# Hybrid encoder layer: scores of branch B on both row halves of TensorE, and new orders of loads, first steps of A and value products

### What is the reference?

```python
def reference(...):                      # SEQ = 512, D = 1024, one layer, float32
    n = rms_norm(h, norm1_g) * (1 + scale1) + shift1
    z = n @ w_in                         # all inputs of the branches A, B, C and the gates
    h = h + gate1 * hybrid_mixer(n, ...)
    n = rms_norm(h, norm2_g) * (1 + scale2) + shift2
    return h + gate2 * peer_ffn(n, ...)  # 8 heads x 16 experts, gathered from a table of 16384 rows
def stick_breaking_attention(q, k, v):   # branch B: 8 heads of 64
    q, k = rms_norm(q, q_gain), rms_norm(k, k_gain)
    z = einsum('bqhd,bshd->bhqs', q, k) * 64 ** -0.5
    log_beta, log_keep = log_sigmoid(z), where(strict, log_sigmoid(-z), 0)
    later = cumsum(log_keep, reverse) - log_keep
    return einsum('bhqs,bshd->bqhd', where(strict, exp(log_beta + later), 0), v)
```

### What does the change do?

1. Keys and queries of heads 2 to 7 (tokens 128 to 511) are copied by four DMAs, issued by ScalarE in step 17 of A, into the other row half (`kb_crossed`, `qb_crossed`). Of the four score matmuls of such a head, key tiles 1 and 3 use the copies, so that consecutive matmuls use different row halves.
2. Value products of heads 0 to 5 go in pairs at steps 3, 5 and 7, alternating between the two heads (whose outputs lie in different column halves), ahead of the gate product; heads 6 and 7 stay single. Four `beta` buffers in place of three, one `spb` in place of two.
3. The rest of the constants and the small weights load after the weights of projection 0, and only the small projection waits for them. Projection 7 uses slot 0 and not 1; the merge weights change slots with it.
4. `rest_sum(3)` follows the norm's factors (`stat_r`). The last three of the eight gain products of B's queries and keys come in A's steps 0 and 1. In A's step 1 the projection comes before the transposes.

```diff
-        stream += [("proj", proj, 1 + proj % 2 if proj < 7 else 1)] + [("mod2", k, 0) for k in mods]
+        stream += [("proj", proj, 1 + proj % 2 if proj < 7 else 0)] + [("mod2", k, 0) for k in mods]
-    merges = [("merge", i, i % (NSLOT - 1)) for i in range(3 * len(GROUPS))]
+    merges = [("merge", i, (i + 1) % (NSLOT - 1)) for i in range(3 * len(GROUPS))]
...
-        spb = [area("x", B_COLS * i, B_COLS) for i in range(2)]
+        spb = area("x", 0, B_COLS)
-        beta = [area("qa", B_COLS, B_COLS), area("qa", 2 * B_COLS, B_COLS), area("pen", 0, B_COLS)]
+        beta = [area("x", B_COLS, B_COLS), area("qa", B_COLS, B_COLS), area("qa", 2 * B_COLS, B_COLS), area("pen", 0, B_COLS)]
+        crossed = area("ya", 2 * T, 3 * 4 * T).rearrange("p (c w) -> p c w", c=3)
+        kb_crossed, qb_crossed = crossed[:, :, 0:3 * P], crossed[:, :, 3 * P:6 * P]
...
+                if (kind, i) == ("proj", 0):
                     sp.dma_start(area("const", C_RESET, C_END - C_RESET), cst[:, C_RESET:C_END]).then_inc(ld_small, 16)
...
-            pe.wait_ge(ld_small, 4 * 16)
...
                     elif kind == "s":
+                        pe.wait_ge(ld_small, 4 * 16)
...
+                if it == 1:
+                    project(job_after(it))
                 if 1 <= it <= NA:
...
-                if job_after(it) is not None:
+                if it > 1 and job_after(it) is not None:
                     project(job_after(it))
...
+            def values_b(heads):
+                pe.wait_ge(s["a_exp"], heads[-1] + 1)
+                if heads[0] == 0:
+                    pe.wait_ge(s["proj_out"], NJ)
+                elif heads[0] % 2 == 0:
+                    pe.wait_ge(s["yb_out"], heads[0] // 2)
+                for st in range(TT):
+                    for h in heads:
+                        r = HD * (h % 2)
+                        mm = pe.matmul(bank(6, T - P * st, P * st, r, r + HD), vb[:, st, HD * h:HD * (h + 1)],
+                                       beta[h % 4][:, B_OFF[st]:B_OFF[st] + T - P * st],
+                                       start=(st == 0), stop=(st == TT - 1), skip_group_check=True)
+                        if st == TT - 1:
+                            mm.then_inc(s["yb_done"], 1)
...
+                    if it == 2:
+                        pe.wait_ge(s["ka_twice"], 5 * 16)
                     for st in range(TT):
                         n = T - P * st
+                        key, query = kb[r:r + HD, it // 2, P * st:P * (st + 1)], qb[r:r + HD, it // 2, P * st:T]
+                        if it >= 2 and st % 2 == 1:
+                            o = HD - r
+                            key = kb_crossed[o:o + HD, it // 2 - 1, P * (st - 1):P * st]
+                            query = qb_crossed[o:o + HD, it // 2 - 1, P * (st - 1):T - P]
+                        mm = pe.matmul(ps[:, B_OFF[st]:B_OFF[st] + n], key, query, start=True, stop=True)
...
+                if it < HB and it % 2 == 1 and it >= 3:
+                    values_b((it - 3, it - 2))
                 if it < HB:
                     gate_product(it)
-                if it >= 2:
...
+                else:
+                    values_b((it - 2,))
...
+                    for lo, hi in ((0, HD), (HD, 0)):
+                        act.dma_start(kb_crossed[hi:hi + HD], kb[lo:lo + HD, 1:4, P:T]).then_inc(s["ka_twice"], 16)
+                        act.dma_start(qb_crossed[hi:hi + HD], qb[lo:lo + HD, 1:4, P:T]).then_inc(s["ka_twice"], 16)
...
-            rest_sum(3)
             dve.wait_ge(s["stat_rt"], 1)
             for at in both:
                 ins = inverse_root(st_r[at], st_rt[at], st_var[at], st_t[at])
             ins.then_inc(s["stat_r"], 1)
+            rest_sum(3)
...
-            for t in range(8):
+            def normed_b(t):
...
+            for t in range(5):
+                normed_b(t)
...
+                for t in {0: (5, 6), 1: (7,)}.get(it, ()):
+                    normed_b(t)
```

More of the change, by code:

```diff
@@ L854, in _ @@
                         pe.wait_ge(s["zb_min"], it)
+                    if it == 2:
+                        pe.wait_ge(s["ka_twice"], 5 * 16)
                     for st in range(TT):
                         n = T - P * st
-                        mm = pe.matmul(ps[:, B_OFF[st]:B_OFF[st] + n], kb[r:r + HD, it // 2, P * st:P * (st + 1)],
-                                       qb[r:r + HD, it // 2, P * st:T], start=True, stop=True)
+                        key, query = kb[r:r + HD, it // 2, P * st:P * (st + 1)], qb[r:r + HD, it // 2, P * st:T]
[4 more added lines that the diff above has]
+                        mm = pe.matmul(ps[:, B_OFF[st]:B_OFF[st] + n], key, query, start=True, stop=True)
                     mm.then_inc(s["zb_done"], 1)
@@ L1393, in _ @@
                     z = ps[:, 0:B_COLS]
-                    sp_, kp = spb[it % 2], keep[it % 2]
+                    sp_, kp = spb, keep[it % 2]
                     act.wait_ge(s["zb_done"], it + 1)
-                    if it >= 2:
-                        act.wait_ge(s["beta_ready"], it - 1)
+                    if it >= 1:
+                        act.wait_ge(s["beta_ready"], it)
                     act.activation(sp_, z, ACT.Abs, scale=HD ** -0.5).then_inc(s["zb_abs"], 1)
@@ L1430, in _ @@
                     act.wait_ge(s["sum_ready"], h + 1)
-                    act.activation(beta[h % 3], beta[h % 3], ACT.Exp).then_inc(s["a_exp"], 1)
+                    act.activation(beta[h % 4], beta[h % 4], ACT.Exp).then_inc(s["a_exp"], 1)
                 if it >= 2 and it % 2 == 1:
@@ L1822, in _ @@
                     z = ps[:, 0:B_COLS]
-                    kp, bt, sp_ = keep[it % 2], beta[it % 3], spb[it % 2]
+                    kp, bt, sp_ = keep[it % 2], beta[it % 4], spb
                     dve.wait_ge(s["zb_relu"], it + 1)
-                    if it >= 3:
-                        dve.wait_ge(s["yb_done"], it - 2)
+                    if it >= 4:
+                        dve.wait_ge(s["yb_done"], it - 3)
                     dve.tensor_scalar(bt, z, HD ** -0.5, 0.0, ALU.mult, ALU.min).then_inc(s["zb_min"], 1)
@@ L1844, in _ @@
                     bch = c_b.rearrange("p (c l) -> p c l", l=CH)
+                    dve.wait_ge(s["yb_done"], HB - 3)
                     dve.tensor_copy(c_e0[:, 0:2 * T], c_b)
@@ L1852, in _ @@
                     dve.wait_ge(s["beta_ready"], h + 1)
-                    dve.tensor_tensor(beta[h % 3], beta[h % 3], ps[:, 1536:1536 + B_COLS], ALU.add).then_inc(s["sum_ready"], 1)
+                    dve.tensor_tensor(beta[h % 4], beta[h % 4], ps[:, 1536:1536 + B_COLS], ALU.add).then_inc(s["sum_ready"], 1)
                 if it == 2:
```

### Where does the old version spend its time?

One profiled execution on the slowest core, in us unless ns is written; L12 is line 12 of the kernel. 1 busy time (PEld: TensorE's weight loads), 2 busy tenths in 40 slices (PEclk: granted clock), 3 DMA queues, 4 the chain that ended last, 5 costly groups with the idle time before them and its releaser, 6 DMA issues.

```text
span 2024.1 us, 17888 instructions
## 1 busy us (share of the span) xinstructions
PE 1656.6 (82%) x5634; PEld 928.2 (46%) x5634; DVE 1424.0 (70%) x3346; ACT 583.6 (29%) x1279; POOL 627.7 (31%) x542
## 2 busy tenths in 40 slices
PE   5899989989998898998888857777877776767666
PEld 3443445668786565665555423334433222222222
DVE  0455623667238788877787899778777778887876
ACT  3121215573224353442212323222222222222221
POOL 0000001210013434333334445444444544444441
PEclk8899998999999999999999988889878787888888
DMA  9633020122539999999999999999999999999995
GB/s 378 252 137 121 1 88 36 52 94 79 217 133 384 416 417 417 417 399 408 417 419 415 419 414 404 420 419 420 420 420 421 420 419 420 420 419 420 420 419 230
DMA packets 89184, 659.79 MB, mean 326 GB/s; under 512 B 9969, under 2 KB 10241, under 8 KB 15489
## 3 DMA queue, kind: packets, MB, share of 16 engines
q0 software_dynamic: 73728, 536.90, 64.4%
q1 hardware_dynamic: 14768, 120.75, 15.0%
q10 hardware_dynamic: 592, 0.98, 0.1%
HBM read 655.52 MB, written 2.82 MB: 325 GB/s over the span
## 4 chain that ended last, share of the span: by engine, by line
PE 37%; DMA 36%; DVE 13%; issue 7%; ACT 4%; POOL 2%; DVEq 0%; SPq 0%; POOLq 0%; PEldq 0%
DMA sb<-uv_table,sb 33%; PE ps L1172 10%; PE ps L712 4%; PE ps L710 4%; PE ps L821 3%; DVE sb L2130 3%; PE ps L1035 2%; DVE sb L2154 2%; POOL sb L2297 2%; DMA sb<-w_mod 2%; PE ps L1074 2%; PE ps L1079 2%; PE ps L835 1%; PE ps L1000 1%; PE ps L1098 1%
## 5 line engine op out<-in xcount | busy, mean ns | idle before, releaser
L1172 PE MATMUL ps<-sb 128*128 128x512 f32 x1424 | 778.2, 692 | 271.1 <-ACT sb L1577 267.4
L2297 POOL DMA_INDIRECT sb<-uv_table,sb x512 | 600.7, 1173 | 871.3 <-PE ps L1172 660.2
L2130 DVE CUSTOM_DVE_ANT_0 sb<-sb 128x1024 f32<-128x1024 f32 x512 | 625.4, 1222 | 247.6 <-DMA sb<-uv_table,sb 239.9
L1172 PEld LDWEIGHTS ps<-sb 128*128 128x128 f32 x1424 | 291.9, 216 | 696.9 <-ACT sb L1577 391.3
L1577 ACT ACTIVATE sb<-sb 128x128 f32<-128x128 f32 x356 | 132.0, 397 | 604.8 <-DVE sb L2139 602.5
L2154 DVE SCALAR_TENSOR_TENSOR sb<-sb 128x512 f32<-128x512 f32 x304 | 214.9, 749 | 2.2
L1566 ACT ACTIVATE sb<-sb 128x2 f32<-128x2 f32 x256 | 51.7, 202 | 400.1 <-DVE sb L2130 400.1
L2259 POOL TENSOR_TENSOR sb<-sb 128x128 f32<-128x128 f32 x8 | 13.1, 1636 | 409.5 <-DVE sb L1835 409.5
L710 PE MATMUL ps<-sb 128*128 128x512 f32 (+1 forms) x304 | 127.4, 575 | 4.4 <-DMA sb<-w_proj 4.1
L1035 PE MATMUL ps<-sb 128*128 128x256 f32 (+1 forms) x576 | 116.7, 357 | 0.2 <-issue 0.2
L1035 PEld LDWEIGHTS ps<-sb 128*128 128x128 f32 x576 | 99.8, 196 | 29.5 <-issue 19.4
(11 more groups left out here) (288 smaller groups left out, 1729.7 us busy)
## 6 DMA issues: line engine op xcount, KB each, us to landing
sb<-w_mod SPq DMA_DIRECT2D x11, 2048.0 KB, 8.7
sb<-w_pq SPq DMA_DIRECT2D x18, 1152.0 KB, 10.1
sb<-w_merge SPq DMA_DIRECT2D x24, 768.0 KB, 8.3
sb<-w_proj SPq DMA_DIRECT2D x8, 2048.0 KB, 10.3
sb<-w_merge SPq DMA_DIRECT2D x6, 2304.0 KB, 8.9
sb<-w_out SPq DMA_DIRECT2D x8, 1024.0 KB, 10.6
sb<-uv_table,sb POOLq DMA_INDIRECT x512, 20.2
sb<-w_merge SPq DMA_DIRECT2D x3, 1536.0 KB, 6.6
```

The lines of the kernel that those rows point to most:

```text
L1172: mm = pe.matmul(bank(2 * (t % 2) + f), dgw[m % NDG], row_v(n)[:, T * f:T * (f + 1)], start=(i == 0), stop=(i == PH * PK - 2))
L2130: dve.tensor_tensor_reduce(out=row_u(n), in0=row_u(n), in1=n2_tm(u // PH), scale=1.0, scalar=0.0, op0=ALU.mult, op1=ALU.add, accum_out=dot ...
L2297: pool.indirect_dma_start(out=ring[PLACE[n]], out_offset=None, in_=uv_table, in_offset=bass.IndirectOffsetOnAxis(ap=experts[u % 4][:, i:i ...
```

### How fast was the old version?

| what | value |
|---|---|
| median of 3 runs | 2024.67 us (2021.76 to 2025.08) |
| profiled execution | 2025.95 us, span 2024.1 us |
| busy | PE 1656.6 us (82%), DVE 1424.0 (70%), ACT 583.6 (29%) |
| memory rate in the last 27 slices of the page | 383 to 421 GB/s, the last 230 |
| chain that ended last | PE 37%, DMA 36%, DVE 13%, issue 7% |
| a projection job of 16 matmuls 128x512 with no wait ahead | 7.15 us |
| start of ScalarE's L1412 in heads 4 to 7 of branch B | 381.20, 395.35, 409.98, 424.13 us |

### What did the forecast say?

Up to the gathers the prediction took the chain to run mostly through TensorE and its waits; 18.6 + 7.0 + 3.5 = 29.1 us, less some for waits that reappear, gave 1997 us, range 1989 to 2007.

### What happened to the run time?

Change in run time: -1.2%.

| | before | after |
|---|---|---|
| median | 2024.88 us (2021.76 to 2030.97, 4 runs) | 2001.78 us (1996.51 to 2003.11, 4 runs) |
| ratio, 95% interval | | 0.9877 (0.9848 to 0.9907) |
| profiled span | 2024.1 us | 1999.0 us |
| mean granted TensorE clock | 0.911 | 0.918 |
| TensorE busy | 1656.6 us | 1630.0 us |

The account below looks back on a forecast made before the run.

Parts of the forecast that it names:

- The waits, forecast 18.6 us: Up to the last projection: four TensorE waits of 4.10, 5.29, 3.30 and 5.91 us go, together 18.6 us.
- The clock, forecast 7.0 us: Projections behind three of those waits: 9.51, 9.26 and 9.62 us fall to 7.15 without the wait, 7.0 us.
- a forecast of 25.6: Up to the work behind the last projection's first job: 18.6 us of waits plus 7.0 us of clock.
- Branch B, forecast 3.5 us: Ramp of branch B: faster scores of heads 2 and 3, deferred value product of head 0, about 3.5 us.
- The other side: Branch B: paired value products (up to 4.7 us) delay ScalarE's tanh, denser TensorE work lowers its clock; 2030 us, slower 0.03.
- The sum of 29.1 us: Whole kernel: 18.6 of waits, 7.0 of clock and 3.5 of branch B's ramp, before taking some off for reappearing waits.
- an earlier start is kept through the gathers: Gathers at the end: they run at about 420 GB/s whenever they begin, so an earlier start should last to the end.

### Why was the prediction right, and where it was wrong?

**The main cause.** The gain is the removal of four waits of TensorE ahead of branch B, with the low clock that followed them. Branch B's part is its scores on both row halves and its paired value products. With everything but that part changed, the kernel took 1997.27 us against 2026.62 (ratio 0.9849), and beside the full change, on one chip, 2001.36 us where that took 2000.78. With branch B's part alone it took 2025.5 against 2026.62 us (ratio 0.9996). Of the four waits, the one for the last projection's weights was tested by itself: with its slot alone changed the kernel took 2017.67 us (ratio 0.9956). What the moved modulation sum and A's step 1 are worth comes from the traces of kernels with all of them changed, not from a run of their own.

**The waits, forecast 18.6 us: right to 1 us.** The wait for the first projection's weights went from 4.10 to 0.49 us, that for the QK norm's factors from 5.29 to none, that for the first exponential of A from 3.30 to none, with 0.45 us of issue in its place and 0.69 us of wait at step 2 where 0.37 had stood, and that for the last projection's weights from 5.91 to none. In all 17.6 us were won by waits up to the last projection.

**The clock, forecast 7.0 us: right for the three jobs, and too small in all.** The jobs behind three of the waits fell from 9.51, 9.26 and 9.62 us to 7.15, 7.12 and 7.10, and the granted clock over them rose from about 0.75 to 1.00. With the slot of the last projection alone changed, its job took 7.10 us at a clock of 1.00. So there the low level, 1.2 GHz, came with the idle time, and the whole was worth 8.6 us where the wait was 5.91. The Trainium skill, TensorE: Matmul & The Clock Gate, section "What's actually happening", says that the default state is throttled and that activity releases it; the traces agree at these three places, with 0.74 to 0.76 behind idle time of 3.30 to 5.91 us and 1.00 without.

The prediction left out what else ran slow. The first projection, behind the fourth wait, took 16.39 us before and 15.74 after (14.05 in a second trace of the kernel after, and 15.50 to 16.75 in two other traces with that wait), and the spread of the norm's factors 1.24 and 0.71. The work from the scores of head 0 to the next gate product took 16.20 us before and 14.56 after. This last 1.64 us is there with the slot alone changed too (14.56 us), and not with branch B's part or the order of the loads alone (16.20 us each). Just ahead of that work TensorE had been idle for 0.33 us and no more, so the low level isn't tied to a long wait right before it; why more of that work ran slow before stays open. All the slow stretches together gave 9.8 us.

**What the two together made.** At the work behind the last projection's first job the kernel after was 27.53 us ahead, of which 1.74 us had arisen before anything that the change touches could act (the last turn of x started at 34.44 against 36.18 us, and in a kernel with that part unchanged at 34.86). That leaves 25.8 us for a forecast of 25.6, with 17.6 by waits and 8.2 by clock: an error of 1 us in each term cancelled the other. In branch B, before the exponential of head 0, another 1.64 us of clock came.

**Waits in series were added as if each stood for itself: right here, but only because two parts of the change came together.** With the order of the loads alone changed, the first projection started 5.0 us earlier, the wait for the norm's factors grew from 5.29 to 9.01 us, and the kernel took 2024.75 against 2026.62 us (ratio 0.9992). VectorE was held by the load of a modulation part, which came only 1.8 us earlier. The two terms can be added because the sum that waits for that load was put behind the factors in the same change: there the last of the factors starts at 80.45 us and the sum at 84.70.

**Branch B, forecast 3.5 us: the step that failed.** The prediction counted faster scores of heads 2 and 3 and the deferred value product of head 0. The scores did fall from 2.42 to 1.55 us as forecast, and two value products took 2.38 us where one took 2.37. But ScalarE read head 2 straight behind its own exponential in both kernels, so nothing was won there; at head 3 it had waited 1.71 us for TensorE, and the ramp won 1.8. The bound was to be read from ScalarE's waits and not from TensorE's durations. The prediction also held that less TensorE work in steady state gives nothing; it cost something. TensorE now waits inside each round (6.0 us in all ahead of the sums of later log_keep), and in the last head those sums ran 5.3 us at a clock of 0.69 with branch B's part alone, where they had taken 3.65 at 1.00. So the ramp's gain went back: 0 and not 3.5. The rhythm of the heads, 14.15 to 14.60 us in the prediction, measures 14.15 to 14.63 before and 14.15 to 14.64 after. The Trainium skill, TensorEngine Tiling (Array Packing), section "PSUM Bottleneck", warns that tiling speeds up TensorE but not the evacuation of PSUM; here the trace agrees, with 1.22 to 1.24 us for ScalarE's first read of a head's scores before and after.

**The other side, forecast as denser TensorE work lowering its clock or paired value products holding up the gate: it did not come.** The paired products took 2.38 us and not 4.7, ScalarE's round kept its rhythm, and in branch B the clock fell where TensorE had less to do.

**The time.** 1997 us was forecast, with 1989 to 2007, and 2001.78 measured, 23.1 us below the kernel before; in the repeat, on one chip, the medians lay 25.5 us apart. The sum of 29.1 us was met at the first gather by the one trace (29.3 us), but by luck: branch B gave 0.1 us in place of 3.5 and the waits 1.0 less than forecast, which the 2.8 us more of clock and the 1.74 us of chance made up. In a second trace of the same kernel the lead there was 28.0 us. To the end 25.1 and 27.1 us of it were left, and without branch B's part 27.2 and 31.0 of 27.6 and 32.1. The prediction held that an earlier start is kept through the gathers: it was kept but for 0.4 to 4.2 us. From first gather to end the eight traces of all kernels take 1423.2 to 1427.5 us, the kernel before the least, so this loss isn't put down to the change; what causes this scatter of the gathers stays open.

### What carries over to other kernels?

Add up the waits of the engine that holds the chain, but ask of each what ends the next one: a wait for a load needn't move with the work ahead of it, and here the time won ahead of it vanished until that dependence was cut as well. Count the slow instructions behind a wait of TensorE as part of its price, here 1.1 to 2.5 us for the next job alone, behind waits of 3.3 to 9.0 us, and look further on as well: with the last projection's wait another 1.6 us went, 11 us behind that job. Where ScalarE and VectorE set the rhythm, read from their idle time what faster matmuls can bring, and expect that the idle time opened on TensorE may lower its clock.

### What did the runs show of the hardware?

- Scores with a contraction of 64 rows, put alternately on the two row halves, took 1.55 us in place of 2.42 for the same four products; value products on the two column halves took 2.38 us for two heads in place of 2.37 for one.
- TensorE's clock fell to the low level in the last head of branch B in all three traces with B's part (means of 0.67, 0.68 and 0.69 over 5.2 to 5.5 us), in one of them 23 us earlier as well (0.68 over 5.4 us), and not in the two with the rest of the change alone (1.00 over 380 to 410 us and 375 to 410 us). Ahead of it TensorE had sat idle for 1 to 2.3 us at a time in the rounds of heads 4 to 7, where the kernel before waited 0.7 us at most.
- The low level behind a wait isn't the same from trace to trace. Behind the wait for the norm's factors (4.75 to 9.01 us) the same job took 8.27 to 9.51 us in four traces. Behind one of 1.78 us it took 8.53 us in one trace of a kernel and 7.05 in the other.
- The same kernel's first gather started up to 4.5 us apart in two traces, at 573.27 and 568.74 us. A start 1.5 us earlier, a first projection of 14.05 in place of 15.74 us and that later job make up the difference.
